# Attention as two products made once, v with tokens on partitions, and a second stage with one PSUM bank per role

## The chip, the cores and the metric

The kernel runs on the eight cores of one Trainium2 chip, every core with the same program and with 2048 of the 16384 tokens. The metric is the device time of the slowest core in microseconds. A trace belongs to the slowest core of one profiled execution.

## The reference

One decoder block on x (4 x 4096 x 1024) and a memory (4 x 256 x 1024):

```
h = rms_norm(x, norm_mix_g)
gb, gc, xa, za, u, v, zb = split(h @ w_in)            # 7 x 1024 columns
a  = gb * causal_dwconv3(gc * xa) * silu(za)
vn = LayerNorm(gelu(v)) per head of 128
b  = gelu(u) * (tril(W_s[h]) @ vn + b_s[h]) * silu(zb)  # inside chunks of 128 tokens
x  = x + concat(a, b) @ w_out
h  = rms_norm(x, norm_x_g);  m = rms_norm(mem, norm_mem_g)
k, vv = split(m @ w_kv);  q = h @ w_q                  # 4 heads of 256
x  = x + softmax(q k^T / 16) vv @ w_xo
out = rms_norm(x, norm_final_g)
```

## The kernel before

All operations are recorded in a list (class Prog, lines 30 to 154) and issued per engine in the order of recording. Each operation names the keys it reads and writes; a read waits for the last writer, a write for the last writer and for all readers, across engines by semaphores. Loads are operations of the queue that issues them: if a load must wait, everything recorded later for that engine waits behind it. `cdma` loads constants, SP loads x and stores the output, POOL loads all weights and casts them from fp32 to bf16.

First stage, features on partitions. `norm_T_tile` (line 328) takes 128 tokens: a Square with its sum on ACT, mean and power -0.5 on POOL, scaling on DVE, 8 transposes on PE (line 365), and a copy into hT on ACT or DVE. The last two tokens before the core's own are the halo tile (128 rows, two of them used). `main_mm` (line 413) is a projection of one block of 128 columns of w_in on 512 tokens, 8 matmuls with 512 columns each, into one of three PSUM banks. `order` (line 383) gives the sequence: for each j of the 8 conv blocks gcxa and zagb over four groups tg of 512 tokens, then the eight z_b blocks, then for each of eight heads v and u together. `step_gb` does the conv: three DVE operations into ccv, a multiply into gbc (both with two buffers), and a multiply into mixT on POOL (line 526). `v_step` applies GELU, transposes v on PE (line 438), takes statistics on DVE (442, 445), the scale and shift on POOL (448 to 455), normalises on ACT (460), and multiplies by the head's W_s (466). `kv_phase` makes kT and V from the memory once, in the third conv block. `ws_setup` masks and transposes W_s and folds the LayerNorm shift into Rb, in three parts. The w_out load (line 706) is in four quarters, each of which also writes the keys of w_kv, whose space it takes.

Second stage, tiles of 128 tokens, in `tile_gen` (line 791): w_out product in 32 matmuls (737), residual add (801), RMS norm, transposes (814) and gain (817), q product in 64 matmuls of 128 columns (824), scores (836), exp (840), P V (846) with the sums of P (851), division (857), transposes (864, copied by 867), w_xo product (873), residual add (877), Square (883), final scaling (887), store. Three tiles are in flight, each with two PSUM banks used for all of its steps; lines 908 to 919 write out the order.

Of the kernel before, what the change touches and what calls it, by code (L numbers as in the profile page):

```python
# [12 lines left out]
EPS = 1e-6  # L13
# [169 lines left out]
NSLOT = 7  # L183
PF = 3
NXS = 12
REGB = 35200
WQ_EL = 8192

def build_program():
# [6 lines left out]
    xh_d = din("xh", [128, D])  # L196
# [3 lines left out]
    w_q_d = din("w_q", [D, D])  # L200
# [16 lines left out]
    w_q_v = w_q_d.rearrange("(k p) n -> p k n", p=128)  # L217
# [3 lines left out]
    with ExitStack() as es:  # L221
# [3 lines left out]
        regA = sb("regA", [128, 16400], BF16)  # L225
# [12 lines left out]
        regB = sb("regB", [128, REGB], BF16)  # L238
# [6 lines left out]
        psf = {0: ps[0], 1: ps[1], 2: ps[2], 3: ps[3], 6: ps6, 7: ps7}  # L245
        psT = {4: psT4, 5: psT5}

        hT = regA[:, 0:16400].rearrange("p (k n) -> p k n", k=8)
        wxo = regA[:, 0:8192].rearrange("p (k n) -> p k n", k=8)
        HT_KEYS = [("hT", i) for i in range(4)] + [("hT", "h")]  # L250
        wkv = wout[:, :, :].rearrange("p j n -> p (j n)").rearrange("p (k n) -> p k n", k=8)
        wq = regB[:, 0:WQ_EL].rearrange("p (k n) -> p k n", k=8)
# [4 lines left out]
        def xst_keys(s):  # L257
# [3 lines left out]
        ar = Arena(regB, REGB)  # L261

        ybuf = ar.alloc([2, 2050], BF16)
        gcs = ar.alloc([2, 512], BF16)
        gch = ar.alloc([16], BF16)
        ccv = ar.alloc([2, 512], BF16)
        gbc = ar.alloc([2, 512], BF16)
        gbs = ar.alloc([2, 512], BF16)
        mT = ar.alloc([8, 256], BF16)
        assert ar.off >= WQ_EL, ar.off  # L270
        EARLY_KEYS = ([("y", jy, t) for jy in range(2) for t in (0, 1, 2, 3, "h")] + [("gcs", p) for p in range(2)]
                      + ["gch"] + [("ccv", p) for p in range(2)] + [("gbc", p) for p in range(2)] + [("gbs", p) for p in range(2)]
                      + [("mT", 0), ("mT", 1)])
        X1_OFF = ar.off
        hn = ar.alloc([4, 1024], BF16)
        sqj = ar.alloc([2, 1024], BF16)
        gmixb = ar.alloc([1024], F32)
        wsb = ar.alloc([8, 128], BF16)
        trilb = ar.alloc([128], BF16)
        LATE_END = ar.off  # L280
        LATE_KEYS = [("hn", i) for i in range(4)] + [("sqj", q) for q in range(2)] + ["gmixb", "wsb", "trilb"]
        wblk = ar.alloc([NSLOT, 8, 128], BF16)
        gvT = ar.alloc([2, 512], BF16)
        nmr = ar.alloc([2, 4], F32)
        Abf = ar.alloc([2, 4, 128], BF16)
        spt = ar.alloc([2, 512], BF16)
        gub = ar.alloc([2, 512], BF16)
        stt = ar.alloc([2, 4, 6], F32)
        mvv = ar.alloc([2, 4, 2], F32)
        rs4 = ar.alloc([2, 4], F32)  # L290
        tm4 = ar.alloc([2, 4], F32)
        ss = ar.alloc([NXS + 3], F32)
        rs = ar.alloc([NXS + 3], F32)
        tms = ar.alloc([NXS + 3], F32)
        Rb = ar.alloc([8, 128], F32)
        WcT = ar.alloc([8, 128], BF16)
        NX1 = 4
        ar.off = X1_OFF
        x1 = ar.alloc([NX1, 1024], F32)
        assert ar.off <= LATE_END, (ar.off, LATE_END)  # L300
# [3 lines left out]
        def cdma(q, dst, src, key):  # L304
            cnt["c"] += 1
            P.dma(q, "c%d" % cnt["c"], lambda e: e.dma_start(out=dst, in_=src), writes=[key])
# [5 lines left out]
        def late_consts():  # L312
            cdma("sp", gmem[:], gmem_d, "gmem")
            cdma("sp", gx[:], gx_d, "gx")
            cdma("sp", convw[:], convw_d, "convw")
            cdma("sp", lng[:], lng_d, "lng")
            cdma("sp", lnb[:], lnb_d, "lnb")
            cdma("sp", Rb.rearrange("p h s -> p (h s)"), bsb_d, "Rb")

        tcount = {"n": 0}  # L320
        preloaded = set()
        for tt_ in (1, 3, 5, 7, 9, 11):
            preloaded.add(tt_)
            P.dma("act", "xs%d" % (tt_ % NXS),
                  lambda e, tt_=tt_: e.dma_start(out=xst(tt_ % NXS), in_=x_d[tt_ * 128:(tt_ + 1) * 128, :]),
                  writes=xst_keys(tt_ % NXS))

        def norm_T_tile(src_ap, gvec, gkey, dstT, dst_lo, src_lo, n, dst_keys, gfull=None):
            i = tcount["n"]
            tcount["n"] += 1  # L330
# [644 lines left out]
```

How the kernel before makes its waits and increments, by code:

```python
            def run(engname, engobj):  # L117
                waited = {}
                for o in per_eng[engname]:
                    for d in o.deps:
                        key, val = d.sig
                        if waited.get(key, 0) >= val:
                            continue
                        engobj.wait_ge(sems[key], val)
                        waited[key] = val
                    ins = o.fn(engobj)
                    if o.sig is not None:
                        ins.then_inc(sems[o.sig[0]], 16 if o.stream is not None else 1)
                if engname == "sp":
                    for st in final_wait_streams:
                        key = ("dma", st)
                        if key in counters:
                            engobj.wait_ge(sems[key], counters[key])
```

The softmax here doesn't subtract the row's maximum and nothing guards it: scores larger than these inputs give would overflow.

## Time and profile before

| what | value |
|---|---|
| median of three runs | 756.1 us (755.81 to 756.3) |
| the profiled execution, span of its slowest core | 755.4 us |
| spans of the eight cores | 752.3 to 755.4 us |
| PE, DVE, ACT, POOL busy | 94%, 45%, 37%, 24% |
| chain that ended last | PE 89%, DVE 3%, DMA 3%, issue 2% |
| HBM read, written | 75.13 MB, 8.39 MB |

PE is TensorE, DVE VectorE, ACT ScalarE, POOL GpSimd, SP the engine that only issues transfers here. Busy times are of one engine and can lie beside each other. In the chain of waits a piece is listed with its start, its length and what it is.

### The profile page before, as it was taken

Reading aid. Unit: us, or ns where it says so; the run is one execution under the profiler, and the core shown is the slowest. Engines: PE = TensorE matmul, PEld = TensorE weight load, DVE = VectorE, ACT = ScalarE, POOL = GpSimd, SP = SyncE. Lnnn points to the kernel's source line nnn. Section 1 sums busy time; section 2 is a strip of 40 time slices with the busy share of each in tenths; the row PEclk is TensorE's granted clock in tenths of the full one; section 3 lists DMA queues with packets and bytes.
Section 4 is the critical chain, followed back from the end, with each engine's and each line's share of the span. In section 5 each row is a group of like instructions: output and inputs, shape, how many; then the busy total and the mean of one; then the engine's idle time right before and its main releaser. Section 6 shows DMA issues by size and latency. Waiting matters only on the chain.

```text
span 755.4 us, 14667 instructions; the slowest of 8 cores (752.3 to 755.4 us)
## 1 busy us (share of the span) xinstructions
PE 708.9 (94%) x5000; PEld 391.6 (52%) x5000; DVE 342.7 (45%) x718; ACT 283.1 (37%) x536; POOL 181.3 (24%) x339
## 2 busy tenths in 40 slices
PE   1689999999999999999999999889999999999994
PEld 0335445444444444444555554466666666666672
DVE  1577446063563550003666665434444444444443
ACT  2574223222222223335666665133222333233232
POOL 2464233011312413002545544200100010001000
PEclk9999999999999999999999999989999999999998
DMA  8941976304456757810231100441121211111201
GB/s 225 268 165 30 147 101 103 56 1 85 108 87 93 105 82 102 126 25 1 31 56 29 30 15 2 71 70 58 56 84 59 84 57 57 56 56 58 85 30 56
DMA packets 25448, 56.86 MB, mean 75 GB/s; under 512 B 2976, under 2 KB 7072, under 8 KB 25376
## 3 DMA queue, kind: packets, MB, share of 16 engines
q0 software_dynamic: 16880, 27.60, 24.9%
q1 hardware_dynamic: 7632, 25.20, 10.0%
q10 hardware_dynamic: 864, 3.15, 1.4%
q8 instruction: 41, 0.67, 0.4%
q14 instruction: 31, 0.25, 0.1%
HBM read 75.13 MB, written 8.39 MB: 111 GB/s over the span
## 4 chain that ended last, share of the span: by engine, by line
PE 89%; DVE 3%; DMA 3%; issue 2%; POOL 1%; ACT 1%; SPq 0%; POOLq 0%; DVEq 0%; ACTq 0%
PE ps L413 49%; PE ps L737 15%; PE ps L824 8%; PE ps L873 7%; DMA sb_mixT<-xh 3%; PE ps L846 2%; PE ps L836 2%; PE ps L466 1%; PE psT L438 1%; PE ps L864 1%; PE ps L557 1%; PE ps L566 1%; POOL sb_regB L349 1%; PE ps L814 1%; DVE sb_regB L359 1%
## 5 line engine op out<-in xcount | busy, mean ns | idle before, releaser
L413 PE MATMUL ps<-sb_regA,sb_regB 128*128 128x512 bf16 x1792 | 397.5, 379 | 2.3 <-ACT sb_regA L375 1.5
L413 PEld LDWEIGHTS ps<-sb_regA,sb_regB 128*128 128x128 bf16 x1792 | 171.7, 97 | 207.3 <-issue 7.4
L737 PE MATMUL ps<-sb_wout,sb_mixT 128*128 128x512 bf16 x512 | 115.2, 379 | 0.8 <-DVE sb_regB L469 0.8
L737 PEld LDWEIGHTS ps<-sb_wout,sb_mixT 128*128 128x128 bf16 x512 | 48.4, 98 | 54.6 <-issue 1.1
L526 POOL TENSOR_TENSOR sb_mixT<-sb_mixT,sb_regB 128x512 bf16<-128x512 bf16 x32 | 36.9, 1153 | 161.3 <-DVE sb_regB L524 150.8
L520 DVE SCALAR_TENSOR_TENSOR sb_regB<-sb_regB,sb_convw 128x512 bf16<-128x512 bf16 x64 | 63.8, 997 | 6.7
L460 ACT ACTIVATE sb_regB<-psT,sb_regB 128x128 bf16<-128x128 bf16 x128 | 48.2, 457 | 46.7 <-POOL sb_regB L455 46.7
L824 PE MATMUL ps<-sb_regB 128*128 128x128 bf16 x1024 | 62.2, 223 | 2.2 <-DVE sb_regB L817 2.2
L783 POOL TENSOR_SCALAR sb_regB<-sb_regB 128x1 f32<-128x1 f32 x32 | 6.1, 190 | 238.1 <-ACT sb_regB L806 126.1
L495 DVE TENSOR_TENSOR sb_regB<-ps,sb_regB 128x512 bf16<-128x512 f32 x32 | 22.1, 691 | 87.9 <-PE ps L413 87.9
L824 PEld LDWEIGHTS ps<-sb_regB 128*128 128x128 bf16 x1024 | 60.3, 100 | 2.5 <-issue 2.5
L873 PE MATMUL ps<-sb_regA,sb_regB 128*128 128x512 bf16 x256 | 57.9, 379 | 1.5 <-ACT sb_regB L867 1.5
L540 DVE TENSOR_TENSOR sb_mixT<-sb_mixT,sb_regB 128x512 bf16<-128x512 bf16 x32 | 13.6, 426 | 99.8 <-ACT sb_regB L538 99.8
L806 ACT ACTIVATE sb_regB<-sb_regB 128x1024 bf16<-128x1024 f32 x16 | 16.9, 1057 | 108.8 <-DVE sb_regB L801 108.8
L483 ACT ACTIVATE sb_regB<-ps 128x512 bf16<-128x512 f32 x32 | 19.1, 596 | 62.3 <-PE ps L413 62.3
L877 DVE TENSOR_TENSOR sb_regB<-ps,sb_regB 128x512 f32<-128x512 f32 x32 | 22.0, 691 | 44.6 <-PE ps L873 44.6
L402 POOL DMA_DIRECT2D sb_regB<-w_in x56 | 31.4, 570 | 35.0 <-PE ps L413 35.0
L873 PEld LDWEIGHTS ps<-sb_regA,sb_regB 128*128 128x128 bf16 x256 | 24.3, 98 | 28.1 <-issue 1.7
L887 DVE SCALAR_TENSOR_TENSOR sb_regB<-sb_regB 128x1024 f32<-128x1024 f32 x16 | 20.5, 1284 | 37.7 <-POOL sb_regB L786 37.7
L883 ACT ACTIVATE sb_regB<-sb_regB 128x1024 bf16<-128x1024 f32 x16 | 16.9, 1056 | 54.9 <-DVE sb_regB L877 54.9
L506 ACT ACTIVATE sb_mixT<-ps 128x512 bf16<-128x512 f32 x32 | 19.1, 597 | 48.1 <-PE ps L413 48.1
L451 POOL TENSOR_TENSOR sb_regB<-sb_regB,sb_mhalf 128x4 f32<-128x4 f32 x32 | 33.2, 1038 | 5.1 <-POOL sb_regB L448 0.7
(90 smaller groups left out, 693.3 us busy)
## 6 DMA issues: line engine op xcount, KB each, us to landing
sb_regB<-w_in POOLq DMA_DIRECT2D x56, 256.0 KB, 6.6
sb_regB<-x SPq DMA_DIRECT2D x16, 512.0 KB, 3.8
out<-sb_regB SPq DMA_DIRECT2D x16, 512.0 KB, 2.8
sb_mixT<-x SPq DMA_DIRECT2D x10, 512.0 KB, 18.3
sb_wout<-w_kv POOLq DMA_DIRECT2D x4, 1024.0 KB, 17.1
sb_wout<-w_out POOLq DMA_DIRECT2D x4, 1024.0 KB, 13.9
sb_mixT<-x ACTq DMA_DIRECT2D x6, 512.0 KB, 18.1
sb_regB<-w_q POOLq DMA_DIRECT2D x2, 1024.0 KB, 17.5
```

The source lines that it names most:

```text
L402: lambda e, slot=slot, col=col: e.dma_start(out=wblk[:, slot, :, :], in_=w_in_d[col:col + 128, :].rearrange("p (k n) -> p k n", k=8)),
L413: P.pe(lambda e, k=k, b=b: e.matmul(out=psf[b][:, :], lhsT=wblk[:, slot, k, :], rhs=hT[:, k, 2 + tg * 512:2 + (tg + 1) * 512], start=(k == ...
L451: P.pool(lambda e: e.tensor_tensor(out=rs4[:, par, :], in0=tm4[:, par, :], in1=mhalf[:, :], op=ALU.pow), reads=[("tm4", par), "mhalf"], wr ...
L460: P.act(lambda e, ck=ck: e.activation(out=Abf[:, par, ck, :], in_=psT[tb][:, ck * 128:(ck + 1) * 128], func=AF.Identity, scale=rs4[:, par, ...
L495: P.dve(lambda e: e.tensor_tensor(out=ybuf[:, jy, 2 + tg * 512:2 + (tg + 1) * 512], in0=psf[b2][:, :], in1=gcs[:, p2, :], op=ALU.mult), re ...
L520: P.dve(lambda e, kk=kk: e.scalar_tensor_tensor(out=ccv[:, p2, :], in0=ybuf[:, jy, tg * 512 + kk:tg * 512 + kk + 512], scalar=convw[:, j * ...
L526: P.pool(lambda e: e.tensor_tensor(out=mixT[:, j, tg * 512:(tg + 1) * 512], in0=mixT[:, j, tg * 512:(tg + 1) * 512], in1=gbc[:, p2, :], op ...
L737: P.pe(lambda e, cg=cg, jc=jc: e.matmul(out=psf[B[cg]][:, :], lhsT=mixT[:, jc, r0:r0 + 128], rhs=wout[:, jc, cg * 512:(cg + 1) * 512], sta ...
L824: P.pe(lambda e, c=c, k=k, bq=bq: e.matmul(out=psf[bq][:, (c % 4) * 128:(c % 4 + 1) * 128], lhsT=wq[:, k, c * 128:(c + 1) * 128], rhs=Tb[: ...
L873: P.pe(lambda e, cg=cg, k=k: e.matmul(out=psf[B[cg]][:, :], lhsT=Tb[:, sl, k, :], rhs=wxo[:, k, cg * 512:(cg + 1) * 512], start=(k == 0), ...
L877: P.dve(lambda e, cg=cg: e.tensor_tensor(out=x1[:, xl, cg * 512:(cg + 1) * 512], in0=psf[B[cg]][:, :], in1=x1[:, xl, cg * 512:(cg + 1) * 5 ...
L887: P.dve(lambda e: e.scalar_tensor_tensor(out=x1[:, xl, :], in0=x1[:, xl, :], scalar=rsb[:, sl:sl + 1], in1=gfin, op0=ALU.mult, op1=ALU.mul ...
```

## The change

The scores q k^T of a token row x are x w_q k^T. The changed kernel makes A = w_q k^T for all four heads once (`a_part`, 1024 x 1024, with the norm gain folded in as a scale per row), and VW = vv w_xo per head once (`vw_part`). `kv_part` produces both kT and V transposed. w_q is given transposed. w_q, w_xo, kT and V lie for a while in rows of mixT that are not yet in use. Per tile only the scores from A and the product with VW are left, and the softmax has tokens on partitions: maximum, exp with its sum, reciprocal and scaling over rows; P is transposed on PE.

v is projected with tokens on partitions, 512 columns of w_in at a time, so it isn't transposed. The order is conv, then v and u in two groups of four heads, then z_b. The weight ring has 12 slots for 7, and the loads are issued at other places. The norm of a tile is in four parts (`front1`, `front2`, `mid`, `back`), all x loads are on SP, the halo has 32 rows. gbc is gone: the product goes into ccv.

Second stage: banks 0 and 1 for w_out, 2 and 3 for the scores, 4 and 5 for the two kinds of transposes, 6 and 7 for the output; the norm's scale is applied in the exp.

```diff
-        kT = sb("kT", [128, 8, 256], BF16)
-        Vt = sb("Vt", [128, 2, 1024], BF16)
+        regA = sb("regA", [128, BF_A], BF16)
+        regV = sb("regV", [128, BF_VW], BF16)
+        wring = sb("wring", [128, NSLOT, 1024], BF16)
...
+            P.dve(lambda e: e.tensor_tensor(out=ccv[:, p2, :], in0=gbs[:, p2, :], in1=ccv[:, p2, :], op=ALU.mult),
+                  reads=[("gbs", p2), ("ccv", p2)], writes=[("ccv", p2)])
+            P.pool(lambda e: e.tensor_tensor(out=mixT[:, j, tg * 512:(tg + 1) * 512],
+                                             in0=mixT[:, j, tg * 512:(tg + 1) * 512], in1=ccv[:, p2, :], op=ALU.mult),
...
+        KB = (0, 1, 2, 6, 7)
+        kvn = {"n": 0}
+        def kv_bank():
+            kvn["n"] += 1
+            return KB[kvn["n"] % 5]
...
+        def a_part(k):
+            for half in range(2):
+                b = kv_bank()
+                for hh in range(2):
+                    h = 2 * half + hh
+                    for kk in range(2):
...
+                        P.pe(lambda e, b=b, hh=hh, kk=kk, wq_ap=wq_ap, kt_ap=kt_ap: e.matmul(
+                            out=bank(b)[:, hh * 256:(hh + 1) * 256], lhsT=wq_ap[:, k * 128:(k + 1) * 128], rhs=kt_ap,
+                            start=(kk == 0), stop=(kk == 1)),
...
+        def vw_part(c):
+            h, mt = divmod(c, 2)
+            for half in range(2):
+                b = kv_bank()
+                for kk in range(2):
...
+                        out=bank(b), lhsT=vt_ap[:, mt * 128:(mt + 1) * 128], rhs=xo_ap[:, half * 512:(half + 1) * 512],
...
+        for t_ in mem_t:
+            t_[0]()
+            t_[1]()
...
+            if j == 1:
+                for t_ in mem_t:
+                    t_[2]()
...
+            if j == 3:
...
+                ws_setup(1)
+                for c in range(8):
+                    kv_part(c)
+            if j == 4:
...
+                ws_setup(2)
+                for c in range(8, 16):
+                    kv_part(c)
+            if j == 5:
+                for g in range(4):
+                    P.dma("pool", "wout%d" % g,
+                          lambda e, g=g: e.dma_start(out=wout[:, 4 * g:4 * g + 4, :], in_=w_out_v[:, 4 * g:4 * g + 4, :]),
+                          writes=[("wout", g)] + WKV_KEYS)
+                for k in range(8):
+                    a_part(k)
+            if j == 6:
+                for c in range(8):
+                    vw_part(c)
...
+        for s in range(9):
...
+            for i in range(4):
+                if cur is not None:
+                    nf = v_tile(cur[0], cur[1], i)
...
+                if prv is not None:
+                    u_mm(prv[0], prv[1], i)
+                if nq:
+                    nq.pop(0)()
...
+        def sc_half(tt, half):
+            sl = tt % 2
+            b = 2 + half
+            for k in range(8):
+                P.pe(lambda e, k=k: e.matmul(out=bank(b), lhsT=Tb[:, sl, k, :],
+                                             rhs=Am[:, k, half * 512:(half + 1) * 512], start=(k == 0), stop=(k == 7)),
+                     reads=[("Tb", sl), ("A", k, half)], writes=[("ps", b)])
+            hs = slice(2 * half, 2 * half + 2)
+            P.dve(lambda e: e.tensor_reduce(out=mxs[:, sl, hs], in_=bank(b).rearrange("p (h m) -> p h m", h=2),
+                                            op=ALU.max, axis=mybir.AxisListType.X),
+                  reads=[("ps", b)], writes=[("mxs", sl, half)])
+            P.dve(lambda e: e.tensor_scalar(out=nb[:, sl, hs], in0=mxs[:, sl, hs], scalar1=rsa[:, sl:sl + 1],
+                                            scalar2=-1.0, op0=ALU.mult, op1=ALU.mult),
...
+            for hh in range(2):
+                h = 2 * half + hh
+                P.act(lambda e, h=h, hh=hh: e.activation(out=E32[:, sl, h * 256:(h + 1) * 256],
+                                                         in_=bank(b)[:, hh * 256:(hh + 1) * 256], func=AF.Exp,
+                                                         scale=rsa[:, sl:sl + 1], bias=nb[:, sl, h:h + 1],
+                                                         accum_out=den[:, sl, h:h + 1]),
...
+            P.dve(lambda e: e.reciprocal(out=rden[:, sl, hs], in_=den[:, sl, hs]),
...
+        for n in range(NT + 2):
+            if n < NT:
+                s1_half(n, 0)
+            if 0 <= n - 1 < NT:
+                t1(n - 1)
+            if 0 <= n - 2 < NT:
+                t2(n - 2)
+            if n < NT:
+                s1_half(n, 1)
+            if 0 <= n - 1 < NT:
+                sc_half(n - 1, 0)
+                sc_half(n - 1, 1)
+            if 0 <= n - 2 < NT:
+                o_half(n - 2, 0)
+                o_half(n - 2, 1)
+                fin(n - 2)
+                if n + 2 < NT:
+                    x1_load(n + 2)
```

## Rows read from the trace of the kernel before

**Rows 1.** Page, busy us (share of the span) and instructions of each engine.

```profile
PE 708.9 (94%) x5000; PEld 391.6 (52%) x5000; DVE 342.7 (45%) x718; ACT 283.1 (37%) x536; POOL 181.3 (24%) x339
```

**Rows 2.** By stretch: us, then busy PE, PEld, DVE, ACT, POOL; clock, DMA share, GB/s.

```profile
464.20:510.00 45.80, 40.19 (x327) 25.88 (x328) 18.20 (x41) 13.84 (x27) 8.23 (x19) 0.93 0.35 58
510.00:727.30 217.30, 217.30 (x2068) 142.44 (x2066) 94.61 (x130) 68.46 (x117) 19.21 (x52) 1.00 0.18 62
727.30:747.00 19.70, 16.92 (x186) 11.90 (x184) 9.02 (x13) 7.48 (x12) 1.48 (x4) 1.00 0.07 27
```

**Rows 3.** Chain of waits, second stage: start us, us, what.

```profile
510.71 3.45 PE ps L737 x16
...
518.70 0.45 PE ps L864 x8
...
522.72 3.45 PE ps L873 x16
...
527.51 3.45 PE ps L737 x16
```

**Rows 4.** Chain of waits, first stage: K, V, 128 projection matmuls, two v+u steps.

```profile
127.77 6.99 PE ps L557 x64
134.76 6.92 PE ps L566 x32
...
231.47 27.65 PE ps L413 x128
...
353.65 3.45 PE ps L413 x16
357.55 3.45 PE ps L413 x16
```

**Rows 5.** DMA issues of two w_out quarters: KB, us from issue to landing.

```profile
sb_wout<-w_out POOLq DMA_DIRECT2D x1, 1024.0 KB, 14.6
...
sb_wout<-w_out POOLq DMA_DIRECT2D x1, 1024.0 KB, 9.1
```

**Rows 6.** Waits of POOL (us, times, longest), and its timeline at a w_out load.

```profile
POOL sb_wout L706 <- DMA sb_wout<-w_out: 13.3, 1, 13.3
...
259.30 0.77 POOL L706 DMA_DIRECT2D sb_wout<-w_out  x1
```

**Rows 7.** Groups by line and shape: busy us, mean ns of one, idle before.

```profile
L801 DVE TENSOR_TENSOR sb_regB<-ps,sb_regB 128x512 f32<-128x512 f32 x32 | 21.7, 685 | 16.5 <-PE ps L737 16.4
...
L817 DVE TENSOR_TENSOR sb_regB<-ps,sb_gx 128x1024 bf16<-128x1024 bf16 x16 | 19.5, 1218 | 3.2 <-PE ps L814 3.2
...
L840 ACT ACTIVATE sb_regB<-ps 128x512 bf16<-128x512 f32 x32 | 17.1, 584 | 0.9 <-PE ps L836 0.9
...
L809 DVE TENSOR_SCALAR sb_regB<-sb_regB 128x1024 bf16<-128x1024 f32 x16 | 12.1, 754 | 38.8 <-POOL sb_regB L786 38.8
...
L560 ACT ACTIVATE sb_kT<-ps 128x256 bf16<-128x256 f32 x8 | 3.1, 384 | 3.7 <-PE ps L557 3.7
```

**Rows 8.** Waits of DVE: us in total, times, longest.

```profile
DVE sb_regB L887 <- POOL sb_regB L786: 37.7, 16, 3.0
```

**Rows 9.** Timeline of the head: start us, us, engine, line.

```profile
27.86 2.73 PE L413 MATMUL ps<-sb_regA,sb_regB 128*128 128x512 bf16 x6
...
36.33 1.28 DVE L359 SCALAR_TENSOR_TENSOR sb_regB<-sb_mixT,sb_regB 128x1024 bf16<-128x1024 f32 x1 [0.51 <-POOL sb_regB L349]
...
71.55 3.62 PE L413 MATMUL ps<-sb_regA,sb_regB 128*128 128x512 bf16 x16
```

**Rows 10.** Timeline, DVE at the corrections to Rb.

```profile
214.09 3.52 DVE L594 SCALAR_TENSOR_TENSOR sb_regB<-ps,sb_lnb,sb_regB 128x128 f32<-128x128 f32 x8
```

**Rows 11.** Timeline, PE behind the opening gaps of the second stage.

```profile
499.73 6.19 PE L824 MATMUL ps<-sb_regB 128*128 128x128 bf16 x64
```

**Rows 12.** Timeline, one v tile from statistics to normalisation.

```profile
346.99 0.88 DVE L442 BATCH_NORM_STATS2 sb_regB<-psT 128x6 f32<-128x128 bf16 x4
...
350.59 1.51 ACT L460 ACTIVATE sb_regB<-psT,sb_regB 128x128 bf16<-128x128 bf16 x4 [0.37 <-POOL sb_regB L455]
```

More of the change, by code:

```diff
@@ new lines, in build_program @@
+        late_consts()
+        for tt in range(4):
+            tiles[tt][0]()
+            load_block_upto(1 + tt)
+        for tt in range(4):
+            tiles[tt][1]()
+        tiles[0][2]()
+        tiles[1][2]()
+        tiles[0][3]()
+        tiles[2][2]()
+        tiles[1][3]()
+        tiles[3][2]()
+        tiles[2][3]()
+        tiles[3][3]()
+        halo[0]()
+        halo[1]()
+        halo[2]()
+        halo[3]()
+        for tt in range(4, 8):
+            tiles[tt][0]()
+            tiles[tt][1]()
@@ L647, in build_program @@
+        bi = 0
         for tg in range(4):
[L648 to L651 removed]
+            g_ = [tiles[4 * (tg + 1) + q] for q in range(4)] if tg + 1 < 4 else None
             hp = step_gcxa(bi, bi + 1, 0, tg, defer_halo=True)
             if g_ is not None:
[L654 to L655 removed]
@@ L742, in x1_load, with once @@
+        seen = set()
+        def once(tag, keys):
+            if tag in seen:
+                return []
+            seen.add(tag)
+            return list(keys)
         def x1_load(tt):
@@ new lines, in s1_half @@
+            for jc in range(16):
+                P.pe(lambda e, jc=jc: e.matmul(out=bank(cg), lhsT=mixT[:, jc, r0:r0 + 128],
+                                               rhs=wout[:, jc, cg * 512:(cg + 1) * 512],
+                                               start=(jc == 0), stop=(jc == 15)),
+                     reads=[("mix", jc, tt // 4), ("wout", jc // 4)], writes=[("ps", cg)])
+            P.dve(lambda e: e.tensor_tensor(out=x1v(xl)[:, cg * 512:(cg + 1) * 512], in0=bank(cg),
+                                            in1=x1v(xl)[:, cg * 512:(cg + 1) * 512], op=ALU.add),
+                  reads=[("ps", cg), ("x1", xl, cg)], writes=[("x1", xl, cg)])
@@ new lines, in s1_half @@
+            if cg == 0:
+                return
+            sl = tt % 2
+            P.dve(lambda e: e.tensor_copy(out=tokb[:, sl, :], in_=x1v(xl)),
+                  reads=X1K(tt), writes=[("tokb", sl)] + once(("tokb", sl), HT_KEYS))
+            P.act(lambda e: e.activation(out=sq2, in_=x1v(xl), func=AF.Square, accum_out=ssa[:, sl:sl + 1]),
+                  reads=X1K(tt), writes=["sq2", ("ass", sl)] + once("sq2", [("sqz", 0), ("sqz", 1)]))
+            pool_rstd(ssa, tma, rsa, sl, "a", 256.0)
@@ L908, in build_program @@
[L908 to L919 removed]
+                     reads=[("tokb", sl), "ident"], writes=[("ps", 4)])
@@ new lines, in o_half @@
+        def o_half(tt, cg):
+            sl = tt % 2
+            xl = tt % NX1
+            b = 6 + cg
+            for c in range(8):
+                P.pe(lambda e, c=c: e.matmul(out=bank(b), lhsT=PT[:, sl, c, :], rhs=VW[:, c, cg * 512:(cg + 1) * 512],
+                                             start=(c == 0), stop=(c == 7)),
+                     reads=[("PT", sl), ("VW", c, cg)], writes=[("ps", b)])
+            P.dve(lambda e: e.tensor_tensor(out=x1v(xl)[:, cg * 512:(cg + 1) * 512], in0=bank(b),
+                                            in1=x1v(xl)[:, cg * 512:(cg + 1) * 512], op=ALU.add),
+                  reads=[("ps", b), ("x1", xl, cg)], writes=[("x1", xl, cg)])
```

879 lines of the change are left out of this document (393 added, 486 removed).

## The prediction

> **What bounds the kernel now.** I read busy time by engine first: PE works 708.9 of 755.4 us, DVE and ACT under half of it [rows 1]. The table by stretch says where the other 46 us are: PE is busy 217.30 of 217.30 us in the middle of the second stage, 40.19 of 45.80 where that stage starts, 16.92 of 19.70 where it ends [rows 2]; the rest lies in the head. So PE's own instructions are the time, and the chain of waits gives their pace. In the second stage a tile takes 527.51 - 510.71 = 16.80 us, of which 8 transposes are 0.45 and 16 matmuls of 512 columns 3.45, for w_xo and for each half of w_out [rows 3]. In the first stage a v+u step takes 3.90 us, 3.45 of it projection [rows 4]. The span stands for the median: 756.1 - 755.4 = 0.7 us lies around it.
>
> **Second stage.** A tile now has 32 matmuls of 512 for w_out, 16 for the scores (x against A), 16 for P against VW, and twice 8 transposes: 4 x 3.45 + 2 x 0.45 = 14.7 us [rows 3]. The q product, the four score blocks, the P V products and the column of sums go. Per tile 16.8 - 14.7 = 2.1, over 16 tiles -33.4.
> Around the tiles the old stage, from its first w_out matmul at 464.2 to PE's end at 747.0, has 282.8 - 16 x 16.8 = 14 us of starting and ending [rows 2]. For the new one I follow the last tile. The copy of Tb (1.0) stands on ACT behind the last-but-two tile's Square, which waits for both its additions: PE idles 3 us before the last scores. Then P(15) needs the DVE chain (below), and PT(15) is queued on DVE behind the additions and the scaling of tile 14, which waits 2.4 us for POOL [rows 8]: 6 us more. With 1.5 at the start (exp table, first P) and 2.5 for matmuls at half clock after these gaps, 13 us. After the old opening gaps 64 q matmuls took 6.19 us [rows 11], where they need 3.6: that is the 2.5. Stage 2: 14.7 x 16 + 13.4 = 248.8, -34.0.
> DVE must keep that pace, since its queue holds waits: per tile two adds from PSUM for w_out and two for the output, 0.69 each [rows 7], the PT copy 0.7, tokb 0.75 [rows 7], the final scaling 1.28 behind a wait of 2.4 [rows 8], and twice a softmax half. A half is a max over 512 fp32 from PSUM (not in the trace; between 0.69, an add of that size, and 1.22, 1024 bf16 from PSUM; I take 0.69, same source and element count), a small op 0.16, two exps of 256 columns (0.38 each as the 256-column copy, at most 0.58 as the 512-column exp) with 0.19 to read the sum, a reciprocal 0.18, two scalings of 256 (a quarter of 754 ns, so 0.25; at most 0.43) and 0.1 at each hand-over [rows 7]: 2.85. Loop: 2 x 2.85 + 2.76 + 1.45 + 3.7 = 13.6 us, under 14.7. Covered, by 1.1.
>
> **First stage, v with tokens on partitions.** 32 steps lose 4 transposes of 128 columns, 0.226 each step: -7.2. The rest of the PE work is the same count of the same matmuls. The norm chain: statistics at 346.99, normalisation at 350.59, 3.6 us [rows 12]; ACT needs 0.6 + 0.6 + 1.5 per v tile, so with the chain two tiles deep about 2.9 us per v+u pair against 3.68 on PE. Covered in the steady state. The opening has four v tiles without u: the first GELU waits 2.4 us for POOL's last conv multiply (they share memory) and a table load of 1.3, and then the normalisations hold the GELUs behind them on ACT's queue. I get 2.5 us of PE idle. Net -4.2 (the old window also left 0.4 to the next stage). Moving z_b behind it costs one more table load under four PSUM banks: nothing on PE.
>
> **Products made once.** K and V: 64 + 64 matmuls of 256 columns, 13.9 us as before [rows 4]; with V transposed a stall of 0.8 goes. A: 64 of 256 columns, +6.9. VW: 32 of 512, +6.9 [rows 4]. Evictions alternate ACT and DVE, 0.6 and 0.69 against 0.86 us of PE for two. Sum +13.0.
>
> **A bank wait.** At j=4 the corrections to Rb (8 DVE operations, 3.52 us [rows 10], banks 6 and 7) stand directly before kv_part(8), whose first bank is 7. DVE comes free 1.2 us after PE's last conv matmul and ends at 4.7; PE is there at 0.45. +4.3, and 1 for the clock; between 3 and 7.
>
> **A queue wait.** At j=5 the four w_out loads are issued back to back on POOL, and each also writes all WKV keys, so each waits on POOL for the previous one to land. The old kernel shows it: POOL sat 13.3 us in such a wait [rows 6]. Landing took 9.1 us alone and 14.6 with four weight blocks around it [rows 5]. Here the first has two blocks ahead (12 us), the others none: with issue 12.5 + 9.6 + 9.6 = 31.7 (all as the short row 28.8, all as the long one 45.3). The first is issued about 3.6 after PE ends j=4 (259.30 against 231.47 + 27.65 - 3.45 = 255.7 [rows 4, 6]), so POOL is free for the conv multiply of tg 0, with the last issues, at 37.3. ccv has two buffers: DVE stops at tg 2 until then, then does 2.4 + 2.4 us of conv work before it evicts for vw_part. PE in that time: A 6.9, j=5 28.0, six half products on the five banks 2.6, so it stops at 37.5 and goes on at 43.9. +6.4, and 2.5 for the clock: +8.9. By the two ends +3.5 and +22.
> The Trainium skill has another price (DMA: Bandwidth & Descriptors, the fit for one DMA under the anatomy of the SWDGE path): 2.0 us plus bytes at 436 GB/s. For the 2.1 MB a w_out quarter reads that is an estimate of 6.8 us; the trace's 9.1 doesn't agree, and the row decides. By the page the three waits would be about 22 us.
>
> **Head.** Before, projections start at 27.86 and j=1 at 71.55 [rows 9]. x tiles now come on one queue in order of use, blocks behind them, 32 halo rows for 128. But the halo's Square now stands behind the copy of tile 3 on ACT, with POOL, DVE and 8 transposes to follow before PE's first projection; counting x3 as landed at 16 us (before, its Square ran at 18.6) I get 25.9, 2 us earlier. Later normalisations come in pairs POOL-DVE of 1.28 + 0.51 = 1.8 us each [rows 9], twelve of them, and now stand earlier in the queues; I get conv j=0 done 2.5 us earlier. Against it the two memory tiles are normalised only behind tg 3 and PE transposes them at once: ACT, POOL, DVE, PE in a row, PE waits 4. +1.7, between -5 and +5.
>
> **Sum.** +1.7 + 13.0 + 5.3 + 8.9 - 4.2 - 34.0 = -9.3: span 746.1, device time 746.8.
>
> **Rivals.** (1) Slower: the DVE loop sets the second stage's pace. With all upper ends a half is 2.85 + 0.53 + 0.4 + 0.36 = 4.1, the loop 16.2, 1.5 per tile over PE's: +24, 771. It costs time from 14.7, and turns the gain into a loss where a tile needs 14.7 + 9.3 / 16 = 15.3. For it: every DVE wait is inside the queue and the cover is 1.1; against: adds and copies of these sizes are all in the trace at the lower price. Together with a queue wait at its long end (+13 more, 760 by itself) 15%.
> (2) The w_out loads land in time: if the three waits sum to under 25.3, DVE never stops PE and 8.9 goes: 738. For it the page's 6.8 us, against it that no w_out load landed in under 9.1 [rows 5]. 10%.
> (3) The head is better than I follow: x on one queue lands sooner, the first matmul starts at 22 and the memory tiles hide: -5 to -6, 741. 18%.
> (4) The change doesn't do what it says in the v stage: ACT's queue of GELU, GELU, four normalisations needs over 3.68 us a pair, and the transposes' 7.2 are not gained: 754. 5%.
> Forecast: 52%.
>
> **How the numbers follow.** 746.8 is the likeliest case. Its own unknowns (head 5, bank wait 2, queue wait 5, ends of stage 2 4) make it 739 to 755; with the rivals the range is 736 to 759. Under 0.2% (1.5 us) a measurement of this kernel can't tell a change. Slower: 14, same 5, faster 81 in 100.
>
> **What would show it.** A tile period of 14.7 on PE in the second stage with PE never idle in its middle; if the period is longer with PE waiting for P or tokb, rival 1. POOL idle some 30 us on landing w_out in j=5 with PE idle 5 to 8 near vw_part; if that is missing, rival 2. PE idle 4 at kv_part(8) on DVE's Rb. A gap of some 4 us ahead of the memory tiles' transposes. Three gaps in the last 28 us of PE. The prediction is wrong where the stage's gain is not 34, or where the first stage loses more than 29 in all.

## The result: slower, 794.9 us against 756.0, where 746.8 was forecast

| | before | changed |
|---|---|---|
| median of six runs, us | 756.01 (755.49 to 756.81) | 794.86 (791.74 to 795.52) |
| ratio | | 1.0506, interval 1.0487 to 1.0525 |
| spans of the eight cores, profiled execution | 752.3 to 755.4 | 759.4 to 790.2 |
| PE, DVE, ACT, POOL busy | 94%, 45%, 37%, 24% | 91%, 48%, 38%, 23% |

The time lies outside the range of 736 to 759. The spans by core come first, because here they don't agree (core, us, mean granted clock of TensorE):

```profile
core 0: 759.4 us, clock 0.976
core 1: 763.0 us, clock 0.978
core 2: 784.6 us, clock 0.942
core 3: 790.2 us, clock 0.940
...
core 7: 764.8 us, clock 0.971
```

Cores 2 and 3 take 20 to 31 us more than the other six at a lower clock. So there are two losses to explain: what these two have in addition, and why even core 0 needs 759.4 where 746.1 was forecast. In this document a pair is cores 0-1, 2-3, 4-5 or 6-7. Over the six runs 17 of 24 pairs look like cores 2 and 3 (mean clock 0.93 to 0.95), and every run has one at least. A few executions, of the kernel before too (up to 893 us), had a mean clock of 0.81 to 0.92 on some cores; such cores aren't counted as having the low clock described next, and a ratio further on is taken over the runs without a low-clock pair where a kernel has both kinds.

**Loss 1, the granted clock.** The changed kernel's page (slowest core, 3), busy row of PE and clock strip in 40 slices:

```profile
PE 718.7 (91%) x3720; PEld 342.8 (43%) x3720; DVE 376.2 (48%) x854; ACT 303.4 (38%) x613; POOL 183.1 (23%) x339
...
PEclk9999888887788989999999999999999999999998
```

The 7s and 8s from slice 5 to 13 (a slice is 19.8 us) are the finding. Part by part, core 3 of the changed kernel (window, its length, busy of PE and its instructions, PEld, DVE, ACT, POOL, granted clock, share of DMA engines, GB/s):

```profile
86.00:180.00 94.00, 94.00 (x443) 43.52 (x442) 34.65 (x55) 19.74 (x36) 17.22 (x20) 0.82 0.69 100
205.00:260.00 55.00, 53.31 (x284) 27.31 (x282) 21.51 (x34) 14.90 (x26) 6.58 (x8) 0.85 0.44 67
565.00:746.00 181.00, 181.00 (x989) 88.15 (x988) 102.41 (x209) 70.84 (x162) 17.75 (x48) 1.00 0.20 71
```

about the same part on core 0 of the changed kernel:

```profile
80.00:175.00 95.00, 92.62 (x512) 45.48 (x510) 46.14 (x73) 24.36 (x44) 25.56 (x31) 0.99 0.68 103
```

and core 1 of the kernel before:

```profile
83.00:250.00 167.00, 166.16 (x885) 79.10 (x884) 78.71 (x124) 46.18 (x83) 38.98 (x46) 1.00 0.55 85
```

PE is fully busy on core 3 and issues 443 matmuls in 94 us, core 0 512 in 95; of these 323 and 384 are projection matmuls of 512 columns, and the rest is nearly the same on both. A busy engine at a lower clock looks the same as a working one in the busy column; only the clock column and the count tell them apart. The chain shows the moment. Core 3 of the changed kernel (start us, us, what):

```profile
80.21 0.76 DVE sb_regA L381
...
81.11 1.01 PE ps L391 x8
82.12 4.24 PE ps L444 x16
86.36 0.38 PE ps L453 x16
86.73 33.06 PE ps L444 x128
```

and core 0:

```profile
78.08 0.77 DVE sb_regA L381
...
78.98 1.01 PE ps L391 x8
80.00 4.11 PE ps L444 x16
84.11 0.38 PE ps L453 x16
84.49 27.65 PE ps L444 x128
```

On both, PE has waited some 4.6 us ahead of the memory tiles' transposes (L391), comes back at half clock (8 transposes in 1.01 us, at full clock they take 0.45 [rows 3]; the clock is 0.50 from 80 to 84 on core 3) and returns to full. The next 128 projections take 27.65 us on core 0, as before, and 33.06 on core 3. The records of the granted clock on core 3 are 0.8125 from 89 to 250 us, broken only by half clock from 196 to 203 behind the wait at j=4. 161 us at 13/16 of the clock are 161 x 3/16 = 30 us of PE work. From here on "the stretch" is this piece of some 161 us, and a pair "has" it in a run without a trace when its mean clock is 0.925 to 0.957. No core of the kernel before has it in the trace. It isn't wholly absent there: of its 50 executions beside the experiments three had one such pair (781.0, 782.5 and 824.9 us), 3 of 200 pairs.

**Loss 2, core 0.** The waits of PE by what ends them, core 0 of the changed kernel (total us, times, longest):

```profile
PE psT L391 <- DVE sb_regA L385: 18.4, 4, 8.7
PE ps L950 <- DVE sb_regH L942: 5.2, 1, 5.2
PE ps L559 <- DVE sb_regV L516: 5.1, 1, 5.1
PE ps L531 <- DVE sb_Rb L586: 4.7, 1, 4.7
PE psT L391 <- DVE sb_regA L381: 4.6, 1, 4.6
PE ps L444 <- ACT sb_regH L403: 4.0, 2, 3.3
...
PE ps L909 <- ACT sb_regH L902: 3.1, 1, 3.1
```

The first line is the opening, where x tiles are normalised; core 1 of the kernel before waits 20.0 us at the same place. Then come the waits of the change: the memory pause ahead of j=1 (L381), the bank wait (L586), the queue wait (L516), and the gaps at the tail (L902, L942). These were forecast, the 3.3 us on L403 were not. After the forecast ones, matmuls run at half clock: the product behind the bank wait took 8.54 us (64 matmuls, from 177.33) where 6.99 was the price [rows 4]. The queue wait isn't the same on every core: 3.5 us on core 2, 5.1 on core 0, 7.1 on core 7 and 7.2 on core 3.

The second stage did what was forecast. A tile on core 0, chain:

```profile
562.72 3.45 PE ps L880 x16
566.17 0.45 PE psT L899 x8
566.62 0.45 PE psT L939 x8
567.06 3.45 PE ps L880 x16
...
577.42 3.45 PE ps L880 x16
```

577.42 - 562.72 = 14.70 us for 16.80 [rows 3], and on core 3 PE is busy 181.00 of 181.00 us in the middle (window 565 to 746 above; core 0 reaches its tail before 746). The DVE operations that the old trace didn't have (us in all, mean ns):

```profile
L913 DVE TENSOR_REDUCE sb_mxs<-ps 128x2 f32<-128x512 f32 x32 | 22.0, 687 | 4.7 <-PE ps L909 4.7
L931 DVE TENSOR_SCALAR sb_regH<-sb_regH,sb_rden 128x256 bf16<-128x256 f32 x64 | 19.7, 350 | 3.8 <-DVE sb_rden L927 0.5
```

The maximum costs what was taken (0.69), a scaling of 256 columns 0.35 instead of 0.25, and an exp on ACT 0.56 (L921) instead of 0.38, near the forecast's upper bound of 0.58. So the cover over PE was thinner than the 1.1 forecast. In the tile from 577.42 to 592.12 on core 0 DVE waits for PE twice:

```profile
DVE sb_regH L884 <- PE ps L880: 0.4, 1, 0.4
DVE sb_mxs L913 <- PE ps L909: 0.2, 1, 0.2
```

The rest of its idle time lies inside its own loop (on the exps and on POOL's part of the norm), so the loop needs some 14.1 us of the 14.70, and 0.6 are left. At the end the matmuls at half clock cost more than forecast (16 matmuls take 3.45 at full clock, 8 take 1.74):

```profile
717.58 1.74 PE ps L909 x8
...
729.44 3.33 PE ps L909 x8
...
745.38 6.00 PE ps L950 x16
```

### The profile page after: what moved, and what is told of

The parts are those of the page before. It is cut to its first block, busy times and chain, and to the rows that moved or that the text cites. A ratio compares the mean times of both kernels' runs of the same rounds, so it can differ in the third digit from the quotient of the medians.

```text
span 790.2 us, 12331 instructions; the slowest of 8 cores (759.4 to 790.2 us)
## 1 busy us (share of the span) xinstructions
PE 718.7 (91%) x3720; PEld 342.8 (43%) x3720; DVE 376.2 (48%) x854; ACT 303.4 (38%) x613; POOL 183.1 (23%) x339
## 4 chain that ended last, share of the span: by engine, by line
PE 83%; DVE 5%; issue 4%; ACT 3%; POOL 3%; DMA 1%; DVEq 0%; SPq 0%; POOLq 0%; ACTq 0%
PE ps L444 43%; PE ps L880 14%; PE ps L909 6%; PE ps L950 6%; PE ps L732 6%; PE ps L531 2%; DMA sb_mixT<-x 1%; POOL sb_rs L375 1%; PE ps L545 1%; PE ps L559 1%; DVE sb_regE L498 1%; PE psT L939 1%; PE psT L899 1%; ACT sb_regH L921 1%; DVE sb_regH L406 1%
## 5 line engine op out<-in xcount | busy, mean ns | idle before, releaser
L444 PE MATMUL ps<-sb_regH,sb_wring 128*128 128x512 bf16 x1536 | 369.1, 401 | 9.5 <-ACT sb_regH L403 7.4
L444 PEld LDWEIGHTS ps<-sb_regH,sb_wring 128*128 128x128 bf16 x1536 | 154.4, 101 | 210.1 <-issue 92.7
L504 POOL TENSOR_TENSOR sb_mixT<-sb_mixT,sb_regE 128x512 bf16<-128x512 bf16 x32 | 37.3, 1168 | 203.0 <-DVE sb_regE L502 199.9
L498 DVE SCALAR_TENSOR_TENSOR sb_regE<-sb_regE,sb_convw 128x512 bf16<-128x512 bf16 x64 | 61.8, 966 | 6.7
L950 PE MATMUL ps<-sb_regV,sb_regH 128*128 128x512 bf16 x256 | 59.2, 385 | 5.2 <-DVE sb_regH L942 5.2
L909 PE MATMUL ps<-sb_regA,sb_regH 128*128 128x512 bf16 x256 | 59.5, 387 | 3.1 <-ACT sb_regH L902 3.1
L732 PE MATMUL ps<-sb_wring,sb_regH 128*128 128x512 bf16 x256 | 59.8, 379 | 2.4 <-ACT sb_regE L738 2.4
L760 ACT ACTIVATE sb_regE<-sb_regE,sb_nmr,sb_rs 128x128 bf16<-128x128 bf16 x128 | 52.5, 482 | 9.4 <-POOL sb_nmr L754 9.3
L921 ACT ACTIVATE sb_regH<-ps,sb_nb,sb_rsa 128x256 f32<-128x256 f32 x64 | 35.6, 559 | 49.2 <-DVE sb_nb L916 49.2
L461 ACT ACTIVATE sb_regE<-ps 128x512 bf16<-128x512 f32 x32 | 19.1, 596 | 81.1 <-PE ps L444 81.1
L950 PEld LDWEIGHTS ps<-sb_regV,sb_regH 128*128 128x128 bf16 x256 | 25.3, 99 | 36.3 <-issue 7.2
L732 PEld LDWEIGHTS ps<-sb_wring,sb_regH 128*128 128x128 bf16 x256 | 24.3, 98 | 30.0 <-issue 3.3
L385 DVE SCALAR_TENSOR_TENSOR sb_regA<-sb_mixT,sb_rs,sb_regA 128x1024 bf16<-128x1024 f32 (+1 forms) x17 | 21.9, 1286 | 31.0 <-POOL sb_rs L375 23.5
L491 ACT ACTIVATE sb_regE<-ps 128x512 bf16<-128x512 f32 x32 | 19.1, 596 | 38.5 <-PE ps L444 38.5
```

Source lines behind the costliest of these rows:

```text
L444: P.pe(lambda e, k=k, b=b: e.matmul(out=bank(b), lhsT=wring[:, slot, k * 128:(k + 1) * 128], rhs=hT[:, k, 2 + tg * 512:2 + (tg + 1) * 512] ...
L498: P.dve(lambda e, kk=kk: e.scalar_tensor_tensor(out=ccv[:, p2, :], in0=ybuf[:, jy, tg * 512 + kk:tg * 512 + kk + 512], scalar=convw[:, j * ...
L504: P.pool(lambda e: e.tensor_tensor(out=mixT[:, j, tg * 512:(tg + 1) * 512], in0=mixT[:, j, tg * 512:(tg + 1) * 512], in1=ccv[:, p2, :], op ...
L732: P.pe(lambda e, k=k, b=b, slot=slot: e.matmul(out=bank(b), lhsT=hT[:, k, 2 + tt * 128:2 + (tt + 1) * 128], rhs=wring[:, slot, (k % 2) * 5 ...
L760: P.act(lambda e, h=h: e.activation(out=vn[:, ps_, i, h * 128:(h + 1) * 128], in_=vg[:, p2, h * 128:(h + 1) * 128], func=AF.Identity, scal ...
L909: P.pe(lambda e, k=k: e.matmul(out=bank(b), lhsT=Tb[:, sl, k, :], rhs=Am[:, k, half * 512:(half + 1) * 512], start=(k == 0), stop=(k == 7) ...
```

## Experiments

All kernels of a group were run on one chip, beside the kernel before; groups a, c, d and e on four chips. "Changed" is the changed kernel. The theories: (P, the pause theory) PE pauses of 4 to 5 us inside the dense first stage, and with some chance per pair the return from one sets off the stretch at 0.81; (pace) the changed kernel's load as such holds the clock down or its steps are slower, whatever the waits. Each ratio is to the kernel before and stands with its 95% interval.

### Group a: one wait at a time

**a1_mem_early**: the memory tiles' Squares and scalings go back to tg 2 (the loop lands in the `if tg == 2` branch).

```diff
-        for t_ in mem_t:
-            t_[0]()
-            t_[1]()
+                for t_ in mem_t:
+                    t_[0]()
+                    t_[1]()
```

> The changed kernel, with the Squares and scalings of the two memory tiles issued at tg 2 of conv block 0, as in the kernel before, instead of behind tg 3. Theory G: the stretch at a granted clock of 0.81 on a pair of cores (some 160 us, about 30 us of time) is set off by the pause of 4.6 us that all cores have ahead of block j=1, before all go dense at once; without the pause the cores stay at full clock and the time falls to about 757 to 762. Theory D (the dense first stage itself, in the new order and buffers, sets it off): the pause goes, 4.6 us are won, and the stretch stays: about 790. Either way PE no longer waits 4.6 us for the scaling of the first memory tile.

Measured 764.96 us, 1.0098 (1.0082 to 1.0114), 3 us above the 757 to 762 expected. The pause of 4.6 us is gone, but the queue wait of j=5 is 5.1 to 11.5 us on the eight cores. The longest one is 7.2 to 9.7 in the traces of the unedited kernel (result, c1, d1, e1) and 10.6 to 11.5 in those where another wait was removed and this one stayed (a1, d2, a3, e3). On the slowest core of a1 (7):

```profile
PE ps L559 <- DVE sb_regV L516: 11.5, 1, 11.5
```

**a2_wout_free**: only the first w_out load writes the keys of w_kv; the other three take over what the first waits for (`like`), and not the first itself.

```diff
+                o0 = None
                 for g in range(4):
-                    P.dma("pool", "wout%d" % g,
+                    o_ = P.dma("pool", "wout%d" % g,
...
-                          writes=[("wout", g)] + WKV_KEYS)
+                          writes=[("wout", g)] + (WKV_KEYS if g == 0 else []), like=o0)
+                    o0 = o0 or o_
```

> The changed kernel, where the w_out loads 2 to 4 of j=5 no longer write the keys of the first, so that POOL issues all four without waiting. Queue theory (of the prediction): POOL's waits of some 30 us go, DVE isn't held at tg 2, PE's pause of 5.1 us ahead of the VW products and the half clock behind it go: 7 to 9 us less on a core at full clock. Rival: the loads now share the queue with each other and the w_in blocks, and another engine stops PE there; under 3 us. The stretch at 0.81 stays in both theories.

Measured 759.5 us, 1.0035 (1.0021 to 1.0048); the half clock at 260 is gone. **a3_bank_free**: the corrections to Rb behind the products.

```diff
-                ws_setup(2)
                 for c in range(8, 16):
                     kv_part(c)
+                ws_setup(2)
```

> The changed kernel, with the corrections to Rb (ws_setup part 2) behind the eight kv parts of j=4 instead of ahead of them. Bank theory: the wait of 4.7 us of PE for bank 7 and some half clock behind it go, 5 to 6 us less on a core at full clock. Rival: the conv block's own DVE work is now late by the same 3.5 us and PE waits for it in tg 0: no gain. The stretch at 0.81 stays in both.

Measured 763.78 us, 1.0094 (1.0081 to 1.0108). Here too the queue wait is long, 5.4 to 11.5 us. **b1_before_pause**: the kernel before, with the pause alone: its memory tiles' whole norm is moved behind tg 3.

```diff
-            if tg == 2:
-                tcount["n"] = 17
-                mem_t = [norm_T_tile(mem_d[mt * 128:(mt + 1) * 128, :], gmem, "gmem", mT, mt * 128, 0, 128,
...
+        tcount["n"] = 17
+        mem_t = [norm_T_tile(mem_d[mt * 128:(mt + 1) * 128, :], gmem, "gmem", mT, mt * 128, 0, 128,
...
```

> The kernel before, with only the two memory tiles' Squares and scalings moved behind tg 3 of conv block 0, as the change has it. Both theories: PE pauses about 4.5 us ahead of j=1, so at full clock 760 to 762. Theory G (the pause sets off the stretch at 0.81): most runs have pairs of cores at a mean clock near 0.95 and the time is 785 to 792. Theory D: hardly a pair has it, 760 to 762.

Measured 764.62 us, 1.0104 (1.009 to 1.0117): the pause costs the old kernel 7 to 8 us by itself, with half clock at 74 to 81. On this chip only 3 of the 88 pairs of the four kernels had a mean clock in the range of the stretch, and one of the 44 of the kernel before. So the group gives what each edit alone is worth, with a longer queue wait in a1 and a3, and it left open whether each edit had removed the stretch or the chip didn't show it. That called for the unedited kernel beside the others.

### Group c: control, all three, tail, halo

**c1_control**: the changed kernel, unedited.

> The changed kernel once more, nothing edited, beside the kernel before on this chip. Theory C (the stretch at a granted clock of 0.81 belongs to the chip and its power state, not to one edit): no pair of cores has it in most runs here, slowest core 764 to 767, 1.0 to 1.3% slower than before, and the spread of the single edits (a1 to a3) is to be read against this. Theory K (each of the edits a1 to a3 happened to remove it): 785 to 795 as in the first comparison.

Measured 794.47 us (770.26 to 884.01, 8 runs); 13 of 32 pairs with the stretch, and one run without any: 770.26. **c2_three_waits**: the edits of a1, a2 and a3 together.

> The changed kernel with the three edits of a1, a2 and a3 together: memory tiles normalised early, w_out loads without waits on POOL, corrections to Rb behind the kv parts. If the three waits are separate and additive on the path (4.6 + 5.1 + 4.7 us and their half clock): 14 to 18 us less than the unedited kernel at full clock, about 748 to 751, faster than before. If they cover for each other (a wait removed only shows the next one): 755 or more.

Measured **743.61 us, 0.983 (0.9817 to 0.9843)**, 1.7% faster than the kernel before; no pair of 20 with the stretch. The slowest core of its profile:

```profile
core 3: 742.8 us, clock 0.985
```

Against the control's one run without the stretch (770.3) that is 26.7 us, where 14 to 18 were expected. Counted from the same single run, a1, a2 and a3 come to 5.3, 10.8 and 6.5, in sum 22.6; they ran on another chip, where the unedited kernel was not run, so these are rough. Together the edits do more than one by one, which fits a queue wait that is longer where only a1 or a3 is made. The stretch goes with them. **c3_tail_order**: the endings of tiles 13 and 14 wait until the next step's transposes are issued.

```diff
             if 0 <= n - 2 < NT:
                 t2(n - 2)
+            if n >= NT:
+                fin(n - 3)
...
                 o_half(n - 2, 1)
-                fin(n - 2)
+                if n < NT - 1 or n == NT + 1:
+                    fin(n - 2)
```

> The changed kernel, with the final Square and scaling of tiles 13 and 14 issued behind the transposes' copies of the next step instead of ahead of them. Queue-order theory (of the prediction): PE's waits of 3.1 us before the last scores and of 5.2 us before the last output product shrink to about 1 and 2, with less half clock behind them: 7 to 9 us less than the unedited kernel. Rival: the softmax chain of the last tile is long enough by itself, and the gaps only move: under 3 us.

Measured 788.22 us, 1.0433 (1.0415 to 1.0452); 12 of 32 pairs with the stretch. The slowest cores of pairs without it took 758.0 to 762.3, the control's 763.9 to 768.7: the tail order is worth 6 us, for 7 to 9 expected. **c4_halo_early**: the halo's Square and scaling directly behind tile 0's transposes.

```diff
         tiles[0][2]()
+        halo[0]()
+        halo[1]()
...
-        halo[0]()
-        halo[1]()
         halo[2]()
```

> The changed kernel, with the halo tile's Square and scaling issued right behind the transposes of tile 0 instead of behind the copy of tile 3. Start theory: the first projection begins at about 21 instead of 24.3 us and block j=1 3 us earlier than 79.8. Rival (DVE and POOL, 1.8 us per tile, set the pace of the head): the first projection begins earlier, block j=1 doesn't, under 1 us of gain.

Measured 792.35 us (782.64 to 883.46), no interval; 16 of 32 pairs with the stretch. On pairs without it 761.0 to 764.7, some 3 us less than the control, near what runs scatter. In its profile cores 6 and 7 pass the pause ahead of j=1 at full clock afterwards and have 0.81 from 186 to 347, behind the bank wait at j=4. So the pause ahead of j=1 was not the only suspect.

### Group d: which pause

**d1_control**: unedited again, on a third chip.

> The changed kernel once more as the control of this call. So far 9 of its 14 or more timed executions on two occasions had pairs of cores with a stretch of 161 us at a granted clock of 0.81 that starts 5 us behind the pause ahead of block j=1 (or behind the one at j=4). If it is so again: slowest core 785 to 795 in most executions. If this chip doesn't do it: 764 to 767, and then d2 to d4 say nothing on its cause, only on the waits.

Measured 791.49 us, 1.0426 (1.0372 to 1.0479); 17 of 32 pairs. **d2_mem_early_again**: as a1.

> As a1: the changed kernel without the pause ahead of block j=1 (memory tiles normalised early), now beside the control. Theory P (the return from the half clock, after a pause in the dense first stage, sets off the stretch at 0.81; the pause ahead of j=1 is the main one): the stretch is gone or rare where the control has it, 762 to 765. Theory Q (only chance or the chip kept a1 free of it): as often as in the control, 780 to 790.

Measured 763.98 us, 1.0085 (1.007 to 1.01); 2 of 20 pairs with the stretch, in the profile cores 0 and 1 from 181 to 341 us, behind the half clock of the j=4 wait. **d3_mem_pause_only**: the edits of a2 and a3; only the pause ahead of j=1 stays.

> The changed kernel without the waits at j=4 (corrections to Rb) and j=5 (w_out loads on POOL), but with the pause ahead of block j=1. Theory P: that pause is enough, the stretch at 0.81 starts near 89 us as in the control and the slowest core takes 775 to 785 in most executions. Theory S (several pauses must come together before the chip lowers the clock): no stretch, about 753 to 756.

Measured 777.62 us (750.37 to 779.24); 5 of 8 runs have a pair with the stretch, the others take 750.4 to 752.6, ratio 0.9935 (0.9917 to 0.9952). Its cores (the same program, the same pause):

```profile
core 5: 747.7 us, clock 0.982
core 6: 775.4 us, clock 0.944
core 7: 776.0 us, clock 0.944
```

**d4_before_pause_again**: the kernel before with the pause, as b1.

> As b1: the kernel before with only its memory tiles' Squares and scalings moved behind tg 3, so that PE pauses about 4.5 us ahead of block j=1. Theory P: where the control has the stretch at 0.81 this kernel has it as well, 785 to 795. If it stays at 764 to 765 while the control shows it, the pause alone isn't enough and something else of the changed first stage takes part.

Measured 790.57 us (764.37 to 791.06): 4 of 6 runs have one pair at a mean clock near 0.95 and take 790 to 791 us, the other two 764.4, and the ratio 1.0105 (1.0087 to 1.0123) is from those. The new products, orders and rings are absent, and the old kernel comes to 790. Beside it on this chip the kernel before had one such run in 11 (781.0). The kept trace of d4 is of a run at 764.4, so where the low clock lies in the others isn't seen, only that the mean clock fits. The pace theory fails on this run and on c2.

### Group e: one pause each, and the version that this points to

**e1_control**: unedited, on a fourth chip.

> The changed kernel unedited, once more beside the others. Pause theory: three pauses in the dense first stage, the one ahead of j=1, the bank wait at j=4, the queue wait at j=5; where this chip is one on which pauses are followed by it, one to four pairs of cores run some 161 us at a granted clock of 0.81 and the time is 782 to 795; where it is not, 764 to 770. Pace theory: about 790 with the time lost over all steps.

Measured 788.72 us, 1.0446 (1.0396 to 1.0497); 18 of 32 pairs. **e2_bank_wait_only**: the edits of a1 and a2.

> Two of the three waits are gone (memory tiles early, w_out loads free of each other); the bank wait at j=4 stays. Pause theory: 743.6 plus the wait of 4.7 and its half clock, about 750 where no pair falls; if a pause of this length is enough, some runs have a pair at 0.81 from about 177 us on and take 775 to 780. Rival (only the pause ahead of j=1 can start the stretch): 750 in all undisturbed runs, no pair at 0.81.

Measured 777.92 us, 1.0285 (1.0266 to 1.0304); every run has a pair with the stretch, 15 of 28 pairs. Core 3, ahead of the bank wait, behind it, later:

```profile
90.00:170.00 80.00, 79.35 (x440) 39.42 (x438) 41.47 (x64) 22.37 (x40) 20.73 (x23) 1.00 0.75 108
183.00:343.00 160.00, 158.32 (x694) 69.85 (x693) 67.54 (x103) 41.71 (x71) 28.99 (x34) 0.81 0.40 59
350.00:500.00 150.00, 147.73 (x779) 70.12 (x778) 78.16 (x323) 97.92 (x207) 62.47 (x136) 1.00 0.24 40
```

and core 0 of the same execution:

```profile
183.00:343.00 160.00, 155.40 (x818) 73.66 (x819) 81.36 (x178) 60.09 (x113) 45.12 (x70) 1.00 0.45 69
```

The wait on core 3, chain:

```profile
173.55 0.36 DVE sb_Rb L586
...
174.05 9.16 PE ps L531 x64
```

Eight corrections, PE back at 174.05, half clock until 178, then 0.81 from 183 to 343. The rival that only the pause ahead of j=1 can do it falls. **e3_queue_wait_only**: the edits of a1 and a3.

> Memory tiles early, ws_setup(2) behind kv_part: only the wait on the w_out loads at j=5 stays. Pause theory: 743.6 plus 5.1 and its half clock, about 750 where no pair falls, 775 to 780 with a pair at 0.81 from about 260 us on. Rival (only the pause ahead of j=1): 750 in all undisturbed runs.

Measured 756.68 us, 0.9997 (0.9988 to 1.0007), as fast as the kernel before and 7 us above the 750 that was expected. 8 of 12 runs lie between 754.4 and 757.0 without a low-clock pair; two more (775.7 and 789.7) have 2 pairs in the range of the stretch, but no profile of them tells where it lies. The pause is there, and it is the longest of all, 5.1 to 10.6 us on the eight cores. The wait of PE on core 2:

```profile
PE ps L559 <- DVE sb_regV L516: 10.6, 1, 10.6
```

and the chain there:

```profile
231.59 9.95 DMA sb_wout<-w_out
...
251.72 0.70 DVE sb_regV L516
...
252.56 6.74 PE ps L559 x20
```

That explains the 7 us: in this trace the even cores wait 8.3 to 10.6 us and take 753 to 754, the odd ones 5.1 to 6.7 and take 748 to 749. And the simplest form of P, that any such pause sets it off, was too wide: the one at j=5 hardly ever does, though it is up to 10.6 us long for 4.6 and 4.7. What differs (the work that follows, or that the cores come back between 251 and 259 us here and between 174 and 179 in e2) was not told apart. **e4_best**: the edits of a1, a2, a3, c3 and c4.

> All three waits gone, the endings of tiles 13 and 14 behind the next transposes, the halo's Square and scaling behind tile 0's transposes. Pause theory: no pause of 4 us in the dense first stage, so no pair at 0.81; 743.6 less 5 to 6 for the tail and 1 to 2 for the halo: 736 to 738, a ratio of 0.974 to 0.977. Pace theory: about as the control less a few us.

Measured **735.14 us, 0.9719 (0.9707 to 0.9732)**, the fastest version, 21 us under the kernel before. No pair of 20 has the stretch. Page of its slowest core:

```profile
span 733.6 us, 12265 instructions; the slowest of 8 cores (731.1 to 733.6 us)
...
PEclk9999999999999999999999999999999999999997
```

## Why the prediction was wrong, step by step

**The step that failed** is the price of the pauses. The prediction has them as "PE waits 4", "+4.3, and 1 for the clock" and "+6.4, and 2.5 for the clock", and names the place and releaser of each rightly. It took a pause to cost its length and a few matmuls at half clock. The runs show a second consequence of the first two, some 161 us at granted clock 0.81 on one to four pairs, 25 to 30 us by itself: e2's core 3 took 774.9 us beside core 0's 749.8. The slowest core sets the time, so one pair of four is enough: without the stretch the changed kernel takes 770, with it mostly 783 to 795. Of the rivals none had it, and the range's upper end held only a slow DVE loop and a long queue wait. Why the clock falls stays open; the runs show what it follows.

No row of the kernel before's trace shows 0.81: its eight cores work densely from 83 to 250 us at 1.00. The Trainium skill has the level (TensorE: Matmul & The Clock Gate, Part 1, under "Seeing it yourself"): a peak-current limit takes the whole die to 13/16 of the clock soon after a third core of it starts dense matmuls, and holds it while the load lasts. The value agrees with the 0.8125 of the records. The condition doesn't: the kernel before runs eight dense cores without it, in the result's trace it is on one pair and not on the die, and it ends after 161 us while PE works on. That a current limit is what acts here was not tested.

The stretch is not the only failed step. The control's run without it took 770.3, still 23.5 above the forecast and outside the range. **The other terms**, on core 0, which had no stretch (span 759.4 for 746.1):

- Head, +1.7 forecast, +8.3 measured (j=1's projections at 80.00 for 71.71 by the chains; the timeline of [rows 9] has 71.55). The first projection came at 24.3, earlier than the 25.9 taken. But conv j=0 ended at 73.1 and not 68.2, among others by a wait of 3.3 us on the copy at L403 and 16 projections at half clock behind it in 6.43 us for 3.45; the pause was 4.6 for 4. This is the one term beyond its own bounds of -5 to +5.
- Products, bank wait, queue wait: +27.2 forecast, some 27.6 by subtraction (13.3 less 6.6, 0.7 and 5.6 of the other terms leaves 0.4). The bank wait was 4.7 and 1.6 for the clock, the queue wait 5.1 and 1.8 (6.16 us for 20 matmuls). The w_out loads landed in 8.7 us (median; 9.5 on core 3) and POOL waited for them 27.4 us for 31.7; that is above the 25.3 of rival 2, which is wrong. The forecast's low end of +3.5 for this term leaves out the clock that its middle and high end have.
- v stage: 120.4 forecast, 121.1 measured; rival 4 is wrong.
- Second stage: 248.8 forecast (its terms, 14.7 x 16 + 13.4, give 248.6), 254.4 measured (496.93 to 751.37). The period is right to 0.01 us and rival 1 is wrong, but by 0.6 us of cover and not 1.1: the longer exps and scalings used up half of it. The gaps at the tail came to 10.2 us for some 9; half clock behind them cost some 4.1 (3.33 for 1.74, 6.00 for 3.45) for 2.5. Of the 254.4, 16 tiles are 235.2, so some 4.9 are left for the start, for 1.5.
- The other undisturbed cores took up to 768 us. The waits hit them unequally (8 us between cores, 3 before), the queue wait above all, and the sum was made for one core where the slowest sets the time.

So the mechanism of the change, fewer matmuls per tile, gave its 34 us less 6. The edits that placed the waits lost it: with them gone the same change takes 743.6, and with the tail and halo orders 735.1. Read without the stretch, 770 is still slower than 756: the direct price of the three pauses, some 27 together by c2 where about 18 was taken, and the head had already cost the gain.

## What to carry to other kernels

When every core's PE is saturated, price a pause of a few microseconds in the dense part by its length, the half clock after it, and the chance that the clock is then granted lower for long, which here was large on three chips and small on a fourth: a multi-core time is set by the worst pair. Read the span and granted clock of each core before the busy table, and compare matmul counts in equal windows. Before a reordering goes in, list each operation that ends up behind another core-wide dependency (a bank, a queue, a norm chain that PE needs at once) and move those first. Don't price a wait by the run that removes it alone: a1 took away 4.6 us and a later wait was longer. Here five small moves turned +5% into -3%.

## What the runs showed of the hardware

- A granted clock of 0.8125, shared by the two cores of a pair, begins 4 to 8 us after the return from the half clock behind a pause (e1: 185, then 189; e2: 178, then 183; changed kernel: 84, then 89; d3: 83, then 91) and lasts 160 to 161 us wherever it stood in a profile (89 to 250, 91 to 251, 183 to 343, 186 to 347, 189 to 349), across a spell of half clock too. On all 22 cores whose trace has it, it begins behind the pause ahead of j=1 or the bank wait at j=4. Half clock in the head (50 to 57), behind the queue wait, near 520 and at the tail was followed by full clock in every trace.
- It depends on more than the program: it came on 48 of 96 pairs of the unedited kernel on three chips and on 17 of 24 in the first comparison, against 3 of 200 of the kernel before. On the chip of group a the kernels with one wait removed, or the old one with the pause, had it on 3 of 88 pairs; the unedited kernel was not run there.
- With all pauses of that length out of the first stage behind j=0 it came on 0 of 40 pairs (c2, e4; 36 had a mean clock of 0.98 or more, the other four 0.85 to 0.90), near the 3 of 200 of the kernel before.
- A maximum over 512 fp32 columns from PSUM took DVE 687 ns, as an addition of that size (689); an exp of 256 columns with its sum 559 + 193 ns on ACT.
